# Two weight loads under way instead of three, with 512 unused bytes behind each 8 KB row of a weight grain

### Which function is being tuned?

```python
def rmsnorm(x, g):
    r = lax.rsqrt(jnp.mean(x * x, axis=-1, keepdims=True) + EPS)
    return x * r * g

def swiglu(h, w_gate, w_up, w_down):                       # 1024 -> 2816 -> 1024
    return (jax.nn.silu(h @ w_gate) * (h @ w_up)) @ w_down

x = x + 0.5 * swiglu(rmsnorm(x, ffn1_norm), ffn1_w_gate, ffn1_w_up, ffn1_w_down)
p = rmsnorm(x, mix_norm) @ w_in                            # 1024 x 1536: u, v, z
y_a = gmlp_mixer(p[..., :512], p[..., 512:1024], ...)      # 8 heads, causal mixing in chunks of 128
y_b = pool_mixer(p[..., 1024:], pool_w, pool_scale)        # windows 2, 4, 8, 16
x = x + jnp.concatenate([y_a, y_b], axis=-1) @ w_out
x = x + 0.5 * swiglu(rmsnorm(x, ffn2_norm), ffn2_w_gate, ffn2_w_up, ffn2_w_down)
return rmsnorm(x, final_norm)
```

### What was edited?

The steps of the pacing go from three to two: load n now waits for load n - 2, and only loads 0 and 1 wait for no other. In memory each row of a grain is followed by 128 unused floats (PITCH = 2048 + 128), which are not read: a load takes columns 0 to GRAIN of each row. The four pieces of the last grain are addressed as before, in the longer rows.

```diff
+PITCH = GRAIN + P
+
...
-PACED, AHEAD = 3, 3
+PACED, AHEAD = 2, 2
...
                 if n >= PACED:
                     sp.wait_ge(*loaded(n - AHEAD))
                 if n not in PIECED:
-                    sp.dma_start(w_raw[:, n % RING, :], stream[n]).then_inc(w_loaded[n % RING], 16)
+                    sp.dma_start(w_raw[:, n % RING, :], stream[n, :, 0:GRAIN]).then_inc(w_loaded[n % RING], 16)
                     return
...
-    stream = np.empty((N_GRAINS, P, GRAIN), np.float32)
+    padded = np.zeros((N_GRAINS, P, PITCH), np.float32)
+    stream = padded[:, :, 0:GRAIN]
...
-            "in_x": x_t, "in_stream": stream, "in_columns": columns,
+            "in_x": x_t, "in_stream": padded, "in_columns": columns,
```

### What did one profiled run look like?

One profiled execution on the slowest core, in us unless ns is written; L12 is line 12 of the kernel. 1 busy time (PEld: TensorE's weight loads), 2 busy tenths in 40 slices (PEclk: granted clock), 3 DMA queues, 4 the chain that ended last, 5 costly groups with the idle time before them and its releaser, 6 DMA issues.

```text
span 253.3 us, 3787 instructions; the slowest of 8 cores (250.3 to 253.3 us)
## 1 busy us (share of the span) xinstructions
PE 222.8 (88%) x1688; PEld 176.0 (69%) x1688; DVE 36.5 (14%) x98; ACT 20.6 (8%) x43; POOL 5.8 (2%) x15
## 2 busy tenths in 40 slices
PE   0069999999999999999999999997999999876663
PEld 0059999999999999799999859652333334444442
DVE  0020111100111111211112102602011111100002
ACT  2000000000000000000000220301010111000002
POOL 1001000000010000000000002000000000000000
PEclk9999999999999999989999999999999999999999
DMA  6999999999999999999999999999999999999971
GB/s 141 291 343 336 335 356 336 342 342 331 333 345 336 339 320 314 343 342 338 339 344 335 345 347 339 333 348 333 295 301 340 345 298 344 351 351 336 349 258 41
DMA packets 12404, 81.27 MB, mean 321 GB/s; under 512 B 1506, under 2 KB 1762, under 8 KB 2788
## 3 DMA queue, kind: packets, MB, share of 16 engines
q1 hardware_dynamic: 11812, 80.36, 95.0%
q10 hardware_dynamic: 576, 0.67, 1.1%
HBM read 80.77 MB, written 0.26 MB: 320 GB/s over the span
## 4 chain that ended last, share of the span: by engine, by line
PE 65%; issue 26%; DMA 6%; DVE 1%; ACTq 0%; POOLq 0%; POOL 0%; ACT 0%
PE ps L289 32%; PE ps L302 16%; PE ps L312 7%; DMA x_win<-in_x 6%; PE ps L394 3%; PE ps L377 3%; PE ps L267 1%; PE ps L368 1%; PE ps L438 0%; PE ps L407 0%; DVE x_own L673 0%; DVE xm L529 0%; PE ps L442 0%; PE ps L415 0%; POOLq L69 0%
## 5 line engine op out<-in xcount | busy, mean ns | idle before, releaser
L289 PE MATMUL ps<-xm,w_raw 128*128 128x128 f32 x704 | 82.4, 281 | 15.0 <-DVE xm L538 15.0
L289 PEld LDWEIGHTS ps<-xm,w_raw 128*128 128x128 f32 x704 | 81.7, 197 | 15.3 <-issue 13.6
L312 PE MATMUL ps<-w_raw,xm 128*64 128x512 f32 (+1 forms) x224 | 43.0, 535 | 1.3 <-DVE xm L529 0.8
L302 PE MATMUL ps<-hidden,w_raw 128*128 128x128 f32 x352 | 42.7, 283 | 0.0
L302 PEld LDWEIGHTS ps<-hidden,w_raw 128*128 128x128 f32 x352 | 41.6, 198 | 0.8 <-issue 0.8
L312 PEld LDWEIGHTS ps<-w_raw,xm 128*64 128x64 f32 x224 | 15.4, 137 | 24.2 <-issue 20.0
L312 PE MATMUL ps<-w_raw,hidden 128*64 128x256 f32 x176 | 21.2, 383 | 8.2 <-DMA w_raw<-in_stream 7.8
L312 PEld LDWEIGHTS ps<-w_raw,hidden 128*64 128x64 f32 x176 | 13.6, 136 | 15.2 <-issue 11.9
L529 DVE TENSOR_TENSOR gated<-ps,r_wide 128x256 f32<-128x256 f32 x11 | 4.7, 425 | 57.9 <-PE ps L289 57.7
L491 ACT ACTIVATE gated<-gated 128x256 f32<-128x256 f32 x11 | 4.6, 416 | 77.9 <-DVE gated L529 77.9
L535 DVE SCALAR_TENSOR_TENSOR h_own<-ps,half_r,gated 64x512 f32<-64x512 f32 (+1 forms) x6 | 4.3, 710 | 27.9 <-ACT gated L514 27.9
(11 more groups left out here) (71 smaller groups left out, 62.2 us busy)
## 6 DMA issues: line engine op xcount, KB each, us to landing
w_raw<-in_stream SPq DMA_DIRECT2D x75, 1024.0 KB, 9.5
w_raw<-in_stream SPq DMA_DIRECT2D x4, 256.0 KB, 7.1
x_win<-in_x ACTq DMA_DIRECT2D x2, 256.0 KB, 12.1
w_pool<-in_pool SPq DMA_DIRECT2D x1, 256.0 KB, 9.6
w_spatial<-in_spatial SPq DMA_DIRECT2D x1, 256.0 KB, 10.5
out_own<-x_gained SPq DMA_DIRECT2D x1, 128.0 KB, 1.8
out_own<-x_gained ACTq DMA_DIRECT2D x1, 128.0 KB, 2.0
cols<-in_columns ACTq DMA_DIRECT2D x1, 16.0 KB, 12.0
```

The lines of the kernel that those rows point to most:

```text
L289: last = nc.tensor.matmul(ps[:, GU_BANK[g % 2], cut], block_of(n, KD * side + k), xm[:, k, :], start=k == 0, stop=k == KD - 1)
L302: last = nc.tensor.matmul(ps[:, DOWN_BANK[j % 2], 0:P], block_of(n, i % BLOCKS), hidden[:, b, :], start=b == 0, stop=b == FB - 1)
L312: made = nc.tensor.matmul(ps[rows, bank, 0:width], stat, span(n, lo + e * apart, width), start=first, stop=last)
```

### What were the times without the change?

| what | value |
|---|---|
| time, median of three runs | 255.11 us (254.84 to 255.76) |
| time of the profiled execution | 254.98 us |
| its span on the slowest core (core 2) | 253.3 us (250.3 to 253.3 us over the cores) |
| PE busy | 222.8 us, 88% of the span |
| DVE, ACT, POOL busy | 36.5, 20.6, 5.8 us |
| read from memory by a core | 80.77 MB, 320 GB/s over the span |
| queue q1, share of the 16 DMA engines' span | 95.0% |

### What did the forecast say?

The prediction took the kernel to be bound by its stream of weights, expected most of the earlier start to return as waits, and counted 1.1 us of 255.1 for the padding: 254.0 us, range 249.0 to 257.5 us.

### Faster or slower?

The edit cost 9.5% of the run time.

The changed kernel takes 279.25 us (279.01 to 280.76, four runs) against 255.44 us for the kernel before in the same comparison: 1.095 times as long, 95% interval 1.091 to 1.100. That is 24 us more, far outside the range of 249.0 to 257.5 us, and on the other side of the forecast. The profiled execution took 279.01 us. Its span is 277.3 us on the slowest core (core 4) and 270.3 to 277.3 us over the cores, where before it was 250.3 to 253.3 us.

A forecast was written before the change was run, and what follows sets the result against it.

The forecast's parts named there:

- What bounds the kernel: Whole kernel: bound by its stream of weights at 327 to 344 GB/s; the end moves with that rate, not TensorE's start.
- The start: Start of the chain: x_win's 15.02 us shrinks by 2 to 3 us; TensorE starts sooner, most returns as waits for w_raw.
- No hole in the stream: Steady stream: a grain needs at least about 4.9 us (1.8 latency plus 3.1 transfer), leaving 1.3 us of slack.
- the rival: Weight stream: engines finishing unevenly run dry, rate falls 1.5%, kernel takes 259 us; slower by over 0.5% had chance 0.22.
- The padding: Weight reads: rate could rise by up to 2 to 3%, 5 to 7 us; half a per cent counted, 1.1 us.

### Why was the prediction wrong?

**The main cause.** The kernel takes 279.25 instead of 255.44 us because with two loads under way instead of three the stream of weights has a hole once in every grain. Its rate falls from 340 to 313 GB/s between 20 and 60 us, grains follow each other every 3.49 us instead of 3.17, and 75 such steps make the 24 us by which the span grew (253.3 to 277.3 us). The traces show the hole: averaged over the issues of eight cores, the DMA engines move 338 to 351 GB/s in the first 1.5 us behind an issue and 238 to 253 GB/s between 2 and 3 us behind it, while the kernel before stays at 332 to 340 GB/s at every distance. That the number of loads is the cause, and not the 512 bytes of padding, is inferred from this timing; neither half of the change was run by itself. By an estimate from the packets of all eight cores, about 18 us belong to pauses of DMA engines and to the slow packets right behind them, and about 6 us to the other packets, which took 0.396 instead of 0.386 us. Unless the padding deepens the pauses too, its cost can only be among these 6 us.

**What bounds the kernel: right.** The forecast said that the end follows the rate of the stream. The last piece of weights landed about 24 us later (247.0 to 271.1 us), and the span ended 24.0 us later.

**The start: the transfer right, what it is worth for TensorE in part.** The load of x_win was to take 2 to 3 us less, TensorE was to start sooner, and most of it was to come back as waits. The second half of x_win took 12.7 instead of 15.0 us. But the first matmul also needs a small transfer, cols, and that took 12.6 instead of 12.0 us: TensorE started at 14.31 instead of 13.66 us, then had no pause before the second half of x_win, and began its long run of 640 matmuls only 1.0 us sooner (27.59 to 26.57 us). Nothing of it reached the end: TensorE's waits for grains grew from 9.3 to 28.1 us.

**No hole in the stream: wrong, and this is the step that failed.** The forecast took 1.8 us, the time of a 128 KB store with an empty queue, added 3.1 us of transfer, and found 1.3 us of slack under the 6.2 us in which two grains pass at full rate. In fact a grain took 6.9 us to land with two under way. The sum treated a landing as the moment at which 3.1 us of work are still queued, as if the 16 engines were one and a new load moved bytes at once. The traces show neither. The 16 steps by which a load raises its semaphore are spread over 1.35 to 1.53 us, so some engines have gone on to the younger load long before the landing is known; when it is known, 101 to 109 of the younger load's 128 packets are left, about 2.5 us of work on average and less on the engines ahead. Put in chains, each packet behind the one that ended just before it, the packets show where those engines pause: from 1.6 to 2.0 us behind the new issue until 2.1 to 2.5 us behind it (medians of the cores), and the packet behind a pause takes 0.62 us where the others take 0.396. This is the hole: in the step from 2.0 to 2.5 us a packet takes 0.507 us on average, where it took 0.388 before. The Trainium skill, DMA: Bandwidth & Descriptors, section "Anatomy of one DMA — SWDGE (gpsimd) path", puts a fixed cost of about 2 us on a load issued from GpSimd and lays most of it to the confirmation that the last byte has landed. Our loads are issued from SyncE, and here confirmation was small: the last piece landed 0.29 to 0.47 us after its last packet, of 4 bytes, had started. Most of the 1.4 us from the start of the hole to the next landing is the uneven finish.

**The size of the loss: the rival was right in kind and too small.** The strongest way to a slower kernel was named, engines that run dry with one grain queued behind, but priced at 1.5% of the rate and 259 us. The rate between 20 and 60 us fell by 8% (340 to 313 GB/s). On the slowest core the time in which q1, the queue of the weights, had no packet on an engine rose from 5.0% of 253.3 us, 12.7 us, to 10.0% of 277.3 us, 27.7 us: 15 us of the 24. The other 9 us are packets that took longer, 249.6 us of busy time instead of 240.6. About half of this excess is packets right behind a pause.

**The padding: no gain can be seen.** Half a per cent was counted on it, a number that no row stood behind. Outside the trough the padded stream moves 326 to 351 GB/s, against 332 to 340 before, but the loads under way changed with it, so neither a gain nor a small cost of the padding can be read from this. The Trainium skill, DMA: Bandwidth & Descriptors, section "Latency and other measured facts", tells of row pitches of 2 MiB and more that slow copies down, and advises padding the pitch by a few KiB or laying tiles out contiguously. No run here shows such a pitch: the rows before were 8 KB long and stood back to back, already contiguous, and were read at 340 GB/s.

**The slower clock was not on the path.** In the last stages of the slowest core the granted clock fell from 1.00 to 0.83 (220 to 240 us, a mean of stretches at 2.4 GHz and at 1.2 GHz), behind a stretch in which TensorE was busy 28.3 of 40 us, and its busy time grew from 222.8 to 229.1 us. Those 6.3 us are not part of the 24. SyncE waited for TensorE to free a slot of the ring for only 1.0 us in all (1.2 before), so the clock did not hold up the loads, and the time from the last landing to the end did not grow (6.3 to 6.2 us). Core 0 has a clock of 1.00 in the same windows and still spans 272.6 us instead of 251.8.

### What carries over to other kernels?

A pacing depth is a bandwidth setting. Its price is read from a ratio: time to landing plus the delay of the next issue, divided by the loads under way, must not exceed the time in which one load passes at full rate; here two loads of 1 MB had to land in 6.3 us and took 6.9, and the 0.3 us a grain came back 75 times. Don't work out the time to landing at a smaller depth from a short lone transfer. Ask when the first of the engines runs out of work, not the last, and how long a new issue takes to reach it; here a third load covered that, with a DMA share of 1.00. Engines that idle for a part of a microsecond in each load cost the whole kernel once the stream sets its end. And when two settings move in one change, run each by itself, or the gain of one can't be told from the loss of the other.

### What was not expected of the hardware?

With two 1 MB loads queued on 16 engines, the hole opens about 1.4 us before the older load is reported as landed, and the first of that load's 16 semaphore steps comes as early. So the landing is a late signal of free queue space, and it is late by the slowest engine and not by its confirmation (0.29 to 0.47 us). A pause costs more than its length: the 8 KB packet behind it took 0.62 us instead of 0.396. The rate swings both ways: up to 351 GB/s in the 1.5 us behind an issue, above the 332 to 340 of a queue that is never short, and 238 GB/s at the trough.
